# Two-model kernel: first block's attention by pairs of heads, rotations by a shuffle, forget sums by a transfer

### What does this kernel compute?

```python
# first model, each layer: 6 heads A (selected keys), 5 heads B (band, with a bias by distance),
# 5 heads C (forgetting), head width 64, S = 512
def forgetting_attention(q, k, v, f_logit):
    F = jnp.moveaxis(jnp.cumsum(jax.nn.log_sigmoid(f_logit), axis=1), 1, 2)
    logits = q k^T * Dh ** -0.5 + Fq[..., :, None] - F[:, :, None, :]      # causal
    p = softmax(logits); out = p @ v
# A: logits = q k^T * scale where the key is selected, else -inf
# B: logits = q k^T * scale + rel_bias[dist], else -inf
y = gates0 * (o_a @ w_branch_a) + gates1 * (o_b @ w_branch_b) + gates2 * (o_c @ w_branch_c)
x = x + g1 * (y @ w_out)
x = x + g2 * swiglu(modulate(rmsnorm(x)))
# second model, each layer: 4 heads of two maps each, 256 context and 512 token positions
def apply_rope(x, cos, sin):
    x1, x2 = x[..., :HEAD_DIM // 2], x[..., HEAD_DIM // 2:]
    return jnp.concatenate([x1 * cos - x2 * sin, x1 * sin + x2 * cos], axis=-1)
q, k = apply_rope(q, cos, sin), apply_rope(k, cos, sin)       # the 512 tokens only
a = softmax(q k^T * scale); w = a[map 0] - lam * a[map 1]; o = w @ v
# both models: mod = silu(c) @ w_ada + b_ada gives shift, scale and gate of each norm
```

### What does the change do?

In the first model a unit becomes two heads and 128 queries. The scores of the two heads contract over the 64 rows in which each head lies, into two banks, and the value products of the two heads give 64 rows each of one bank, alternating. The zero-padded copies go. Both score banks are free for the next unit when the second head's exponential is done; before, the two banks alternated between units. Stage B has two pairs, and the fifth heads of B and C form a pair of stage C. The forget sums are stored to DRAM and loaded again, broadcast to 128 partitions, and are used without the query's own term, which a softmax does not see. In the second model the channels of queries and keys are ordered so that VectorE's shuffle makes the rotated half. Four slots of the modulation (two in each of two groups) move beside the norms `in2` and `in1` of the second model. The numbers of multiplications in the linear products stay.

```diff
-HEADS = {"A": HA, "B": HB, "C": HC}
-HEAD_ORDER = {"A": tuple(range(HA)), "B": tuple(range(HB)), "C": (4, 0, 1, 2, 3)}
-LAST_VALUES = {"A": ("A", 2), "B": ("B", 1), "C": ("C", 2)}
+PAIRS = {"A": (("A", 0), ("A", 1), ("A", 2)), "B": (("B", 0), ("B", 1)), "C": (("C", 2), ("C", 0), ("C", 1))}
...
+DIAGONALS_AT = {("A", 0): 0, ("A", 3): 1, ("A", 5): 2, ("A", 7): 3, ("B", 5): 4}
+PREPARE_AT = {("A", 2): 0, ("A", 4): 1, ("A", 6): 2, ("A", 8): 3, ("B", 6): 4}
+FORGET_LOADS_AT = {("B", 7): (4,), ("C", 1): (0, 1), ("C", 5): (2, 3)}
...
-        g["gm", L] = slots(n, 20, 24)
+        g["in2", L] = slots(n, 20, 22)
+        g["gm", L] = slots(n, 22, 24)
         if L < DEPTH - 1:
-            g["up2", L] = slots(n, 24, 44)
+            g["up2", L] = slots(n, 24, 42)
+            g["in1", L + 1] = slots(n, 42, 44)
...
+SWAP2 = [(d + 16) % 32 for d in range(32)]
...
+            ada(("in1", L))
         qk_slab(1)
...
-                    for slot in ADA["gm", L][2 * i - 2:2 * i]:
-                        ada_slot(*slot)
+                    ada(("in2", L) if i == 1 else ("gm", L))
...
+                    if c == len(slots) - 1:
+                        free[bk] = ada_moved.at(*slots[-1])
                     yield
-                free[bk] = ada_moved.at(*slots[-1])
...
         def norm(segs, work, which, l):
-            steps = ada_steps(which, l) if which in ("norm1", "norm2") else iter(())
+            steps = ada_steps(which, l) if (which, l) in ADA else iter(())
...
-        def forget_columns(l, bk):
-            tensor.wait_ge(*dve_misc.at(l, "F"))
-            tensor.wait_ge(*free[bk])
-            for j in range(TT):
-                ins = tensor.matmul(bank[bk][:, j * HC:j * HC + HC], F[:, j * P:j * P + P], ident[heads_c, heads_c],
-                                    start=j == 0, stop=j == TT - 1, skip_group_check=True)
-            ins.then_inc(*aside.up(l, "fcol"))
-            free[bk] = dve_misc.at(l, "fcol")
-
...
-        def attend(l, kind):
-            heads = HEADS[kind]
-            units = [(h, i) for h in HEAD_ORDER[kind] for i in range(TT)]
+        def attend(l, stage):
+            units = pair_units(stage)
 
             def scores(u):
-                h, i = units[u]
-                w, bk = (i + 1) * P, u % 2
+                _, kind, t, i = units[u]
+                w = (i + 1) * P
                 if i == 0:
-                    tensor.wait_ge(*padded.at(l, kind, h))
-                    tensor.wait_ge(*(roped.at(l, "A", 3 + h // 2) if kind == "A" else
-                                     moved.at(l, tile_kind(kind, h // 2), "k", h // 2)))
-                    if kind == "C":
-                        row_bank = 6 + u // TT % 2
-                        tensor.wait_ge(*free[row_bank])
-                        tensor.matmul(bank[row_bank][:, :], negsel[heads_c, h, :], F, start=True,
-                                      stop=True).then_inc(*aside.up(l, "nf", h))
-                        free[row_bank] = biased.at(l, u + TT - 1)
-                tensor.wait_ge(*free[bk])
-                q_ = alone[:, half_of(kind, h), i * P:i * P + P]
-                k_ = keys(kind, h // 2)[:, 0:w]
-                if kind == "A":
-                    if u == 0:
-                        tensor.wait_ge(*masked.at(l))
-                    tensor.matmul(bank[bk][:, 0:w], identb[:], maska[:, i, 0:w], start=True, stop=False)
-                    ins = tensor.matmul(bank[bk][:, 0:w], q_, k_, start=False, stop=True)
-                elif kind == "B":
-                    ins = tensor.matmul(bank[bk][:, 0:w], q_, k_, start=True, stop=True)
-                else:
-                    tensor.matmul(bank[bk][:, 0:w], q_, k_, start=True, stop=False, skip_group_check=True)
-                    ins = tensor.matmul(bank[bk][:, w - P:w], identb[:], causal[:], start=False, stop=True,
-                                        skip_group_check=True)
-                ins.then_inc(*scored.up(l, kind, u))
-                free[bk] = probs.at(l, kind, u)
-
-            def turn(u):
-                i, q = units[u][1], u % 2
-                tensor.wait_ge(*normed.at(l, kind, u))
+                    for which, at in (("q", t), ("k", 3 + t)):
+                        tensor.wait_ge(*(roped.at(l, "A", at) if kind == "A" else moved.at(l, kind, which, t)))
+                tensor.wait_ge(*free[0])
+                tensor.wait_ge(*free[1])
+                heads = heads_of(kind, t)
+                for m, (head_kind, _) in enumerate(heads):
+                    rows = slice(HD * m, HD * m + HD)
+                    ins = tensor.matmul(bank[m][:, 0:w], queries(kind, t)[rows, i * P:i * P + P], keys(kind, t)[rows, 0:w],
+                                        start=True, stop=head_kind == "B", skip_group_check=True)
+                if u == 0 and stage == "A":
+                    tensor.wait_ge(*masked.at(l))
+                for m, (head_kind, _) in enumerate(heads):
+                    if head_kind == "A":
+                        ins = tensor.matmul(bank[m][:, 0:w], identb[:], maska[:, i, 0:w], start=False, stop=True,
+                                            skip_group_check=True)
+                    elif head_kind == "C":
+                        ins = tensor.matmul(bank[m][:, w - P:w], identb[:], causal[:], start=False, stop=True,
+                                            skip_group_check=True)
+                ins.then_inc(*scored.up(l, stage, u))
+                free[0] = free[1] = probs.at(l, stage, u, 1)
+
+            def turn(u, m):
+                i, q = units[u][3], 2 * (u % 2) + m
+                tensor.wait_ge(*normed.at(l, stage, u, m))
                 tensor.wait_ge(*free[2])
                 for j in range(i + 1):
                     ins = tensor.transpose(bank[2][:, j * P:j * P + P], prob[:, q, j * P:j * P + P], ident)
-                ins.then_inc(*turned.up(l, kind, u))
-                free[2] = probt_out.at(l, kind, u)
+                ins.then_inc(*turned.up(l, stage, u, m))
+                free[2] = probt_out.at(l, stage, u, m)
 
             def values(u):
-                (h, i), q = units[u], u % 2
-                tensor.wait_ge(*probt_out.at(l, kind, u))
+                p, kind, t, i = units[u]
+                for m in range(2):
+                    tensor.wait_ge(*probt_out.at(l, stage, u, m))
                 if i == 0:
                     tensor.wait_ge(*free[3])
-                    if (kind, h) == ("B", 4):
-                        tensor.wait_ge(*moved.at(l, "C", "vt", 2))
+                    tensor.wait_ge(*moved.at(l, kind, "vt", t))
                 for j in range(i + 1):
-                    ins = tensor.matmul(bank[3][:, i * P:i * P + P], values_of(kind, h // 2)[:, j, :],
-                                        probt[:, q, j * P:j * P + P], start=j == 0, stop=j == i)
-                ins.then_inc(*weighted.up(l, kind, u))
+                    for m in range(2):
+                        rows = slice(HD * m, HD * m + HD)
+                        ins = tensor.matmul(bank[3][rows, i * P:i * P + P], values_of(kind, t)[:, j, rows],
+                                            probt[:, m, j * P:j * P + P], start=j == 0, stop=j == i)
+                ins.then_inc(*weighted.up(l, stage, u))
                 if i == TT - 1:
-                    free[3] = o_lo.at(l, kind, h)
-
-            steps = ada_steps(kind, l) if kind != "C" else iter(())
-            fill = pace(fill1(l, kind), fill_steps(kind), len(units) + 2)
-            scores(0)
-            for u in range(len(units) + 2):
-                if u == 2:
-                    values_kind, c = LAST_VALUES[kind]
-                    tensor.wait_ge(*moved.at(l, values_kind, "vt", c))
-                if u + 1 < len(units):
-                    scores(u + 1)
-                next(fill)
-                if 1 <= u <= len(units):
-                    turn(u - 1)
-                if u >= 2:
-                    values(u - 2)
-                if u % 5 in (1, 3):
+                    free[3] = o_lo.at(l, stage, p)
+
+            steps = ada_steps(stage, l) if stage != "C" else iter(())
+            fill = pace(fill1(l, stage), fill_steps(stage), 3 * len(units))
+            for s in range(len(units) + 1):
+                if s < len(units):
+                    scores(s)
+                for part in range(3):
+                    next(fill, None)
+                    if s:
+                        if part < 2:
+                            turn(s - 1, part)
+                        else:
+                            values(s - 1)
+                if trickles(stage, s):
                     next(steps, None)
             finish(steps)
 
...
 
-            def swap2(part, n, bk):
-                swap((q_t, k_t)[part - 1][:, n, TC:TA], T, bk, (L, "2", part, n), perm2,
-                     moved.at(L, "in2", part, n, "tok"))
...
             if not L:
                 spread_root("tokens", None, 0, root1, T, scaled.at("in1", 0, 0, KT - 1))
...
```

(190 more changed lines are left out.)

151 lines of the change are left out of this document (51 added, 100 removed).

### What does the profiler show before the change?

One profiled execution on the slowest core, in us unless ns is written; L12 is line 12 of the kernel. 1 busy time (PEld: TensorE's weight loads), 2 busy tenths in 40 slices (PEclk: granted clock), 3 DMA queues, 4 the chain that ended last, 5 costly groups with the idle time before them and its releaser, 6 DMA issues.

```text
span 3536.7 us, 42932 instructions
## 1 busy us (share of the span) xinstructions
PE 3411.4 (96%) x17676; PEld 2717.8 (77%) x17676; DVE 1259.7 (36%) x2275; ACT 790.7 (22%) x1606; POOL 1580.3 (45%) x996
## 2 busy tenths in 40 slices
PE   6999999999999999999999899899999999889998
PEld 4667777788876777777778787788888888767887
DVE  4843313311159333132121664541211255541113
ACT  2243411100022434111010234330100123431111
POOL 3423366566545133664565431333333333235664
PEclk8999999999999999999999999999999999999999
DMA  6344133333234441335442210132433321114221
GB/s 199 121 148 148 45 95 101 108 95 96 84 102 127 131 133 50 97 101 161 139 143 84 82 48 26 36 109 72 139 111 101 104 63 48 48 48 143 96 96 60
DMA packets 403628, 347.88 MB, mean 98 GB/s; under 512 B 8933, under 2 KB 400869, under 8 KB 403434
## 3 DMA queue, kind: packets, MB, share of 16 engines
q1 hardware_dynamic: 395584, 337.67, 30.5%
q10 hardware_dynamic: 7850, 7.47, 0.7%
HBM read 343.01 MB, written 2.10 MB: 98 GB/s over the span
## 4 chain that ended last, share of the span: by engine, by line
PE 90%; DVE 4%; ACT 2%; POOL 2%; issue 1%; DMA 1%; ACTq 0%; DVEq 0%; POOLq 0%
PE psum L572 26%; PE psum L574 25%; PE psum L573 25%; PE psum L554 3%; PE psum L859 2%; PE psum L979 1%; PE psum L1008 1%; POOL weights_lo L515 1%; PE psum L847 1%; PE psum L791 1%; PE psum L686 1%; PE psum L834 1%; PE psum L994 1%; PE psum L836 1%; PE psum L832 1%
## 5 line engine op out<-in xcount | busy, mean ns | idle before, releaser
L512 POOL TENSOR_SCALAR weights_hi<-raw_weights 128x1024 fp32r<-128x1024 f32 (+3 forms) x496 | 498.9, 1006 | 1888.6 <-PE psum L574 1589.4
L572 PE MATMUL psum<-h_hi,weights_hi 128*128 128x512 f32 (+1 forms) x2832 | 1143.7, 404 | 38.2 <-DVE h_lo L1909 20.0
L515 POOL TENSOR_TENSOR weights_lo<-raw_weights,weights_hi 128x1024 fp32r<-128x1024 f32 (+3 forms) x496 | 1090.0, 2198 | 41.4
L574 PE MATMUL psum<-h_hi,weights_lo 128*128 128x512 f32 (+1 forms) x2832 | 1078.5, 381 | 0.0
L573 PE MATMUL psum<-h_lo,weights_hi 128*128 128x512 f32 (+1 forms) x2832 | 1073.8, 379 | 0.0
L572 PEld LDWEIGHTS psum<-h_hi,weights_hi 128*128 128x128 f32 x2832 | 538.0, 190 | 203.1 <-issue 65.8
L573 PEld LDWEIGHTS psum<-h_lo,weights_hi 128*128 128x128 f32 x2832 | 538.6, 190 | 117.8 <-issue 17.0
L574 PEld LDWEIGHTS psum<-h_hi,weights_lo 128*128 128x128 f32 x2832 | 537.2, 190 | 110.0
L572 PE MATMUL psum<-hidden_hi,weights_hi 128*128 128x512 f32 (+1 forms) x1120 | 411.6, 367 | 0.0
L573 PE MATMUL psum<-hidden_lo,weights_hi 128*128 128x512 f32 (+1 forms) x1120 | 411.3, 367 | 0.0
L574 PE MATMUL psum<-hidden_hi,weights_lo 128*128 128x512 f32 (+1 forms) x1120 | 410.8, 367 | 0.0
(11 more groups left out here) (275 smaller groups left out, 3571.0 us busy)
## 6 DMA issues: line engine op xcount, KB each, us to landing
raw_weights<-in_ada_w SPq DMA_DIRECT2D x96, 1024.0 KB, 5.3
raw_weights<-in_w_mlp SPq DMA_DIRECT2D x64, 1024.0 KB, 5.3
raw_weights<-in_w_in SPq DMA_DIRECT2D x54, 1024.0 KB, 5.4
raw_weights<-in_w_ffn_in SPq DMA_DIRECT2D x88, 512.0 KB, 5.2
raw_weights<-in_w_out SPq DMA_DIRECT2D x16, 1024.0 KB, 5.0
raw_weights<-in_w_ffn_out SPq DMA_DIRECT2D x16, 1024.0 KB, 5.2
raw_weights<-in_w_in SPq DMA_DIRECT2D x30, 512.0 KB, 4.2
raw_weights<-in_w_branch SPq DMA_DIRECT2D x24, 384.0 KB, 3.0
```

Of the source, the lines that this page charges most:

```text
L512: gpsimd.tensor_scalar(whi[:, r, c0:c1], raw[:, raw_slot, c0:c1], 1.0, 1.0, ALU.mult, ALU.mult).then_inc(*split_hi.up(*key, half))
L515: gpsimd.tensor_tensor(wlo[:, r, c0:c1], raw[:, raw_slot, c0:c1], whi[:, r, c0:c1].bitcast(F32), ALU.subtract).then_inc(*split.up(*key, half))
L572: tensor.matmul(out, sh, mh, start=first, stop=False, skip_group_check=shared)
L574: return tensor.matmul(out, sl, mh, start=False, stop=last, skip_group_check=shared)
```

### How fast was the old version?

| what | before |
|---|---|
| median time | 3538.09 us |
| profiled execution: its own time, its span | 3537.96 us, 3536.7 us |
| granted TensorE clock, mean | 0.983 |
| TensorE matmul busy | 3411.4 us (96%), 17676 instructions |
| weight loads | 2717.8 us (77%) |
| VectorE, ScalarE, GpSimd | 1259.7, 790.7, 1580.3 us |
| chain that ended last | PE 90%, DVE 4%, ACT 2%, POOL 2% |
| stages A, B, C of the first layer, about | 188 to 263, 263 to 353, 353 to 405 us |
| TensorE busy in them | 69.81 of 75, 85.78 of 90, 51.49 of 52 us |

### What happened to the run time?

The edit saved 1.7% of the run time.

The kernel after takes 3474.28 us (median of four runs, 3473.26 to 3475.73) against 3537.2 us before; the ratio is 0.9825, 95% interval 0.9812 to 0.9839.

What follows compares the result with a forecast made beforehand. The prediction took TensorE as the bound and summed value products 25, scores 17, forget sums 10, rotations 15 and modulation slots 4, minus 8 for new waits, to 63 us saved: 3475 us, range 3446 to 3500 us.

Steps and rivals of the forecast that it cites:

- TensorE as the bound: Whole kernel: TensorE, busy 96% of the span, sets the time; work taken from it shows almost in full.
- Value products, 25 us: First model's attention: alternating 64-column halves overlap, so four query blocks take 24 places instead of 40; 25 us less.
- Scores, 17 us: First model's attention: a unit's four score instructions, as halves, take three places instead of four; 17 us less.
- The picture of places: First model's attention: half-width instructions share a place only with a neighbour in the other half; 4(i+1) take 2(i+1)+1 places.
- Forget sums, 10 us: First model: the matmuls spreading the forget sums leave TensorE; 10 us of their 11.2 us busy time counted as saved.
- New waits of the shared score banks, 8 us: First model, stage A and end of B: shared bank release adds waits, first forget row may be late; 8 us charged.
- The work of the first model's attention, 52 us of it counted: First model's attention: TensorE work expected to go, by the terms for value products (25), scores (17) and forget sums (10).
- Second model's rotations, 15 us with the shuffles mostly hidden: Second model's queries and keys: 32 permuting matmuls leave TensorE, 15 us less; about 11 us of VectorE shuffles mostly hidden.
- Moved modulation slots, 4 us: Second model's norms: the moved modulation slots fill a few waits of TensorE there; 4 us less.

### Why the total was right, and which steps were not

The kernel fell from 3537.2 us to 3474.28 us (ratio 0.9825, 0.9812 to 0.9839), 1 us from the forecast of 3475 us. The main cause is that the two heads of a pair share TensorE's array in the first model's attention. With the value products put back to full width the kernel took 3500.37 us, 26.1 us more; with the scores put back to 128 rows it took 3493.07 us, 18.8 us more. Both kernels keep the units of two heads and their order, so it is the halves that save. That the forecast of the total held so closely is luck: the first model's attention gave 8.6 us more than its terms said (52.6 us, not 44), and the second model 8.6 us less (10.4 us, not 19).

- **TensorE as the bound: right.** The step said that work taken from TensorE shows in the time almost in full. It was busy for 96% of the span before and after, and 70.7 us less busy time made the span 64.0 us shorter. In the second model's rotations it did not hold, as told below.
- **Value products, 25 us: right in size.** The step said that products of 64 columns, alternating between two heads, overlap. The run above gives 26.1 us. In the trace sixteen instructions of two heads start 0.054 us apart, where a head's instructions started 0.11 us apart before. The Trainium skill, TensorEngine Tiling (Array Packing), section Key Properties, says that tiles operate independently and can load weights and multiply in parallel; this case's trace agrees, with 16 half-width instructions in 1.09 us.
- **Scores, 17 us: right in time, undersized in work.** The step said that four instructions would take three places, the time of three in a row. When the halves were taken away, the time rose by 18.8 us and TensorE's busy time by 25.4 us. The four instructions of 384 columns took 0.85 us up to the next start with halves and 1.37 us without, so the halves save 38% and not a quarter.
- **The picture of places, in which only neighbours overlap: wrong.** One run kept the half-width products and multiplied all blocks of the first head ahead of the second head's. By that picture a pair of heads would take 36 places instead of 24, and 20 us would come back. The kernel took 3480.15 us, 5.9 us more, and up to six instructions were open at once in the trace. The halves overlap over several instructions.
- **Forget sums, 10 us: right.** The step counted the matmuls that had spread the sums over the partitions. With ten such matmuls added again the kernel took 3485.34 us, 11.1 us more.
- **New waits of the shared score banks, 8 us: wrong wait, and the size is a coincidence.** In the first model's attention TensorE's idle time rose by 7.2 us in both layers together. But the waits for a score bank are 0.9 us, where they were 2.0 us before. All waits within the attention come to about the same sum: 17.8 us before (11.9 us for normalised probabilities, 3.9 us for the zero-padded copies, 2.0 us for banks) and 17.7 us after (10.5 us before the value products, 6.3 us before the transposes, 0.9 us for a bank). New are three: 5.0 us in which the linear products between the units wait for GpSimd to split their weights, 1.1 us for a query tile and 1.0 us that the trace gives to nothing. In stage B of the first layer GpSimd itself had waited 11.2 and 11.9 us for these weights to arrive from DRAM; why they came late stays open.
- **The work of the first model's attention, 52 us of it counted: undersized.** 59.8 us of TensorE's work left those stages. Put back one at a time, value products, scores and forget matmuls cost 30.0, 25.4 and 9.1 us of busy time, so both halves saved more work than their terms of 25 and 17 us.
- **Second model's rotations, 15 us with the shuffles mostly hidden: wrong.** The kernel before with the shuffle alone took 3532.94 us, 4.5 us less than before. Two things failed. The matmuls that left were less work than the 15 us counted: TensorE's work in the two attention parts fell by 11.4 us in the kernel after. And 6.0 us of that came back as idle time, as new waits on the rotated keys (4.0 us) and longer ones on the copied maps (5.7 us against 3.5). The forecast took busy time from TensorE without asking whether VectorE would be there earlier too. A rotated key needs four operations of VectorE instead of three, each 0.7 us where GpSimd does not stretch it, ahead of the release of the bank. The shuffle's own time is a good part of the loss. With the shuffle left out, two waits on keys and two on maps fell by 0.73 to 0.75 us each, near the shuffle's 0.69 us. The kernel as a whole took 3470.36 us (ratio 0.9818, 0.9804 to 0.9831), not apart from the kernel after, and the wait on the keys was 4.1 us in all: the sine product then read SBUF, and the keys' two products grew by 6.4 us, more than the 5.5 us of their shuffles. What the rotation would give without any time for the shuffle is not shown.
- **Moved modulation slots, 4 us: right.** There are six such slots, not four: two stand beside each of three norms of the second model. The second model took 1537.6 us in the trace with the shuffle alone and 1532.3 us with everything, so 5.3 us are the slots' (one execution of each). The trace shows where: TensorE's wait for the norm's output fell from 2.8, 2.8 and 2.5 us to 2.2, 2.1 and 0.8 us at the three norms, and a wait of 0.7, 0.7 and 0.8 us ahead of each is gone.

### What carries over to other kernels?

Where heads of 64 channels are padded to 128, put two of them into the halves of the array: here this gave 26.1 us on the value products and 18.8 us on the scores, and the larger units made TensorE wait no longer within the attention (17.8 us before, 17.7 us after). In the shorter stages 5.0 us more went to waiting for the weights of the products between the units, though; look at those waits too. Take the saving from starts in the trace and not from a model of neighbours. Work that is moved from the bound engine to another one should be priced by what the bound engine waits for afterwards: 11.4 us left TensorE in the second model's attention, and 5.4 us were gained.

### What did the runs show of the hardware?

A multiplication on VectorE with both inputs in SBUF was stretched while GpSimd worked, and one that reads PSUM was not. In the kernel after the cosine product of a key takes 0.68 us at the least and 2.65 us at the most. Of all 16 cosine products the eleven that ran while GpSimd was idle took 0.68 us each, and the five that met GpSimd at work took 0.82 to 2.65 us. The sine product, which reads PSUM, takes 0.70 us in all 16 cases, with GpSimd at work or not. It was so in the kernel before too, with up to 2.61 us. The timelines of VectorE and of GpSimd at one of them:

```profile
3001.03 0.70 DVE L1913 TENSOR_TENSOR psum<-psum,axial_sin 128x512 f32<-128x512 f32 x1
3001.64 2.08 DVE L1914 TENSOR_TENSOR k<-k,axial_cos 128x512 f32<-128x512 f32 x1
3003.82 0.69 DVE L1917 TENSOR_TENSOR k<-psum,k 128x512 f32<-128x512 f32 x1
```

```profile
3000.78 2.40 POOL L524 TENSOR_TENSOR weights_lo<-raw_weights,weights_hi 128x1024 fp32r<-128x1024 f32 x1
```

The cosine product ends at 3003.72 us, 0.54 us after GpSimd's subtraction ended at 3003.18 us, and the other four stretched ones end 0.55 us after an instruction of GpSimd. That fits a product most of which could run only then. With the shuffle left out the sine product read SBUF too; its mean for keys was then 1.29 us, with one of 2.84 us. The Trainium skill, SBUF — State Buffer, section Who interferes with whom, says that `tensor_tensor` with both inputs in SBUF contends with GpSimd's reads; this trace agrees, with 2.08 us against 0.68 us.
